# RMS-norm scale moved from the operands to the results, operand parts double-buffered, expert outputs combined in two column halves

## The edit

The norm's gain stays in the operands, but its per-token factor 1/sqrt(ms + eps) leaves them: `aH` and `aL` are made straight from `hT` and the gain, tile by tile as each `hT` tile is final, and the factor multiplies the results (the v rows by a per-partition scalar, gate and up by a row tile). For q and k, which are normed per head again, the factor cancels but for the inner eps: GpSimd adds eps*(ms + eps) to their squares ahead of the head mean. `aH` and `aL` exist twice, inside the shared work area. x arrives in single tiles with their own semaphores, the first weight piece after two of them. The expert outputs, their DRAM rows, the reload and the final combination are split into two halves of 512 columns, and the down pieces come in an order that ends the first half three pieces early.

```diff
-DOWN = [(0, 0), (1, 0), (0, 1), (1, 1), (2, 0), (2, 1), (3, 0), (3, 1)]
+DOWN = [(0, 0), (2, 0), (0, 1), (1, 0), (1, 1), (2, 1), (3, 0), (3, 1)]
...
-        y_rows = nc.dram_tensor("y_rows", [2 * TM + 1, D], F32).ap()
+        y_rows = [nc.dram_tensor(f"y_rows{hf}", [2 * TM + 1, D // 2], F32).ap() for hf in range(2)]
+        PARTS = 2 * KD * T
+        AREA = 2 * FCH * T + PARTS
+        parts_at = [0, AREA - PARTS]
+        aH = [place(f"aH{x}", o, [P, KD, T], F32R)[0] for x, o in enumerate(parts_at)]
+        aL = [place(f"aL{x}", o + KD * T, [P, KD, T], F32R)[0] for x, o in enumerate(parts_at)]
...
 # SyncE
-            for k in range(KD):
-                sp.dma_start(hT[:, k, :], xT[:, k, :]).then_inc(x_loaded, 16)
+            load_x(0)
+            load_x(1)
             for l in range(DEPTH):
                 for i in range(4):
                     load(w_vf[l, i], AT["v", l] + i)
+                    if l == 0 and i == 0:
+                        for k in range(2, KD):
+                            load_x(k)
...
-            sp.wait_ge(rows_stored, 1)
-            for x in range(NT):
-                sp.dma_start(y12[:, x, :], y_rows[1 + 2 * P * x:1 + 2 * P * (x + 1), :]...
+                        for hf in range(2):
+                            sp.wait_ge(my_stored[hf], (r * E + E) * 16)
+                            for x in range(NT):
+                                sp.dma_start(y12[hf][:, x, :], y_rows[hf][1 + 2 * P * x:1 + 2 * P * (x + 1), :]...
...
 # GpSimd
+                def add_eps(x):
+                    i = l * SQ_PER_LAYER + KD + x
+                    pool.wait_ge(em_ready, l + 1)
+                    pool.wait_ge(sq_ready, i + 1)
+                    nc.gpsimd.tensor_tensor(sq[:, i % 2, :], sq[:, i % 2, :], eps_ms, ALU.add).then_inc(sqe_ready, 1)
...
-                pool.wait_ge(my_copied, n * 2 + 2)
-                nc.gpsimd.indirect_dma_start(out=y_rows[:, :], ... in_=yev[:, :], ...).then_inc(my_stored, 16)
+                for hf in range(2):
+                    pool.wait_ge(my_copied[hf], n + 1)
+                    nc.gpsimd.indirect_dma_start(out=y_rows[hf][:, :], ... in_=yev[:, 512 * hf:512 * hf + 512], ...
+                        ).then_inc(my_stored[hf], 16)
...
 # TensorE
-            first_mean()
...
+                        if i == 3 and x == 0:
+                            pe.wait_ge(sq_used, l * SQ_PER_LAYER + KD)
+                            for y, (s0, _) in enumerate(QT):
+                                col = mm(bank[0][:, 400 + E * y:400 + E * y + E], sqsum[:, s0:s0 + P], mean[:, 0:E], start=True, stop=True)
+                            col.then_inc(mean_done, 1)
...
 # head_mean
-                    pe.wait_ge(sq_ready, i + 1)
+                    pe.wait_ge(sqe_ready, l * NCOL + x + 1)
...
+                    if x == 0:
+                        pe.wait_ge(vb_copied, 4 * l + 3)
+                        norm(l, 0)
...
-                if l < DEPTH - 1:
-                    norm(l, 1)
 # dense chunk
+                            if it is None and c + w == 0:
+                                norm(l, 1)
...
 # ScalarE
-            def norm_rest(l, w):
-                A(rt[:, 0, :], bank[2][:, 0:T], ACT.Sqrt, bias=eps_col[:, 0:1]).then_inc(root_ready, 1)
-                for k in range(KD if 2 * l + w < 3 else 0):
-                    act.wait_ge(a_ready, (2 * l + w) * KD + k + 1)
-                    A(aH[:, k, :], aT[:, k, :], ACT.Copy).then_inc(aH_ready, 1)
+            def part_high(i, k):
+                g0 = PC["g_ffn" if i % 2 else "g_attn"]
+                A(aH[(i + 1) // 2][:, k, :], hT[:, k, :], ACT.Copy, scale=par[:, g0 + k:g0 + k + 1]).then_inc(aH_ready, 1)
...
+            for k in range(KD):
+                act.wait_ge(x_loaded[k], 16)
+                part_high(0, k)
+                if k % 2 and k // 2 < SPL:
+                    split_high(k // 2)
+                square(k, hT[:, k, :])
...
-        A(v_tok[0:r, i, 0:VHALF], bank[i][0:r, 0:VHALF], ACT.Copy)
+        A(v_tok[l][0:r, i, 0:VHALF], bank[i][0:r, 0:VHALF], ACT.Copy, scale=rsc[0:r, i, 0:1])
...
                     norm_square(l, 1, m)
+                    if l < DEPTH - 1:
+                        part_high(2 * l + 1, m)
...
 # VectorE
-            def norm(l, w):
-                V.reciprocal(rs[:, 0, :], rt[:, 0, :]).then_inc(recip_ready, 1)
-                for k in range(KD):
-                    V.scalar_tensor_tensor(aT[:, k, :], hT[:, k, :], par[:, g0 + k:g0 + k + 1], rs[:, 0, :],
-                                           ALU.mult, ALU.mult).then_inc(a_ready, 1)
+            def part_low(i, k):
+                dve.wait_ge(aH_ready, i * KD + k + 1)
+                V.scalar_tensor_tensor(aL[(i + 1) // 2][:, k, :], hT[:, k, :], par[:, g0 + k:g0 + k + 1],
+                                       aH[(i + 1) // 2][:, k, :].bitcast(F32), ALU.mult, ALU.subtract).then_inc(aL_ready, 1)
...
 # dense chunk
+                        V.tensor_tensor(sq[:, c % 2, :], bank[2 * (c % 2)][:, 0:T], rs[:, 0, :], ALU.mult).then_inc(gs_ready, 1)
+                        up = rt[:, c % 2, :]
+                        V.tensor_tensor(up, bank[2 * (c % 2) + 1][:, 0:T], rs[:, 0, :], ALU.mult).then_inc(us_ready, 1)
+                        split_low(p + 1 + SPL, it, 2 * CBODY)
                         V.tensor_tensor(high, sq[:, c % 2, :], up, ALU.mult).then_inc(hH_ready, 1)
-                        V.tensor_tensor(rt[:, c % 2, :], sq[:, c % 2, :], up, ALU.mult).then_inc(htmp_ready, 1)
-                        split_low(p + 1 + SPL, it, 2 * CBODY)
+                        V.tensor_tensor(up, sq[:, c % 2, :], up, ALU.mult).then_inc(htmp_ready, 1)
...
+            for hf in range(2):
+                for x in range(NT):
+                    V.scalar_tensor_tensor(out, y[:, x, 0:512], gcol[:, x:x + 1], bank[YB[x][hf]][:, :], ALU.mult, ALU.add)
+                    V.scalar_tensor_tensor(out, y[:, x, 512:1024], gcol[:, NT + x:NT + x + 1], out, ALU.mult, ALU.add)
```

More of the change, by code:

```diff
@@ L279, in build @@
         aT, _ = place("aT", 0, [P, KD, T])
[L281 to L294, removed]
+        (qk, qbd, v_tok, vb_tok, NFp, NFs, clf_sb, lbd, kc, vc, ksw, vsw, nf_pmt, osm) = ([None] * DEPTH for _ in range(14))
+        for l in range(DEPTH):
+            _o = PARTS if l == 0 else 0
+            qk[l], _o = place(f"qk{l}", _o, [P, NCOL, T])
+            qbd[l], _o = place(f"qbd{l}", _o, [P, 8, 256])
+            v_tok[l], _o = place(f"v_tok{l}", _o, [P, 4, 512])
+            vb_tok[l], _o = place(f"vb_tok{l}", _o, [P, 4, P])
+            NFp[l], _o = place(f"NFp{l}", _o, [P, TP])
+            NFs[l], _o = place(f"NFs{l}", _o, [P, 384])
+            clf_sb[l], _o = place(f"clf_sb{l}", _o, [P, 2, 64])
+            lbd[l], _o = place(f"lbd{l}", _o, [P, 64])
+            kc[l], _o = place(f"kc{l}", _o, [P, 2048])
+            vc[l], _o = place(f"vc{l}", _o, [P, 2048])
+            ksw[l], _o = place(f"ksw{l}", _o, [P, 1024])
+            vsw[l], _o = place(f"vsw{l}", _o, [P, 1024])
+            nf_pmt[l], _o = place(f"nf_pmt{l}", _o, [P, 2 * TP])
+            osm[l], _o = place(f"osm{l}", _o, [P, 256])
         hidH, _o = place("hidH", 0, [P, FCH * T], F32R)
@@ L394, in build @@
         msilu_ready, mh_ready, mhT_done = sem("msilu_ready"), sem("mh_ready"), sem("mhT_done")
[L395 to L398, removed]
+        my_copied, my_stored = ([sem(f"{x}{hf}") for hf in range(2)] for x in ("my_copied", "my_stored"))
+        y12_loaded = [[sem(f"y12_loaded{hf}{x}") for x in range(NT)] for hf in range(2)]
+        hT_done, y_half, y_ready, y_out = (sem(x) for x in ("hT_done", "y_half", "y_ready", "y_out"))
         SB = [4, 5, 6, 2]
@@ L606, in _ @@
                 pool.wait_ge(qbd_zeroed, l + 1)
-                for x, c in enumerate(COLS):
+                def add_eps(x):
[3 more added lines that the diff above has]
+                    nc.gpsimd.tensor_tensor(sq[:, i % 2, :], sq[:, i % 2, :], eps_ms, ALU.add).then_inc(sqe_ready, 1)
+                add_eps(0)
+                add_eps(1)
+                for x, c in enumerate(COLS):
+                    if x + 2 < NCOL:
+                        if x and (COLS[x - 1] < 4 or COLS[x - 1] > 8):
+                            pool.wait_ge(qbd_ready, 8 * l + sum(y < 4 or y > 8 for y in COLS[:x]))
+                        add_eps(x + 2)
+                    pool.wait_ge(sqe_ready, l * NCOL + min(x + 3, NCOL))
                     pool.wait_ge(col_done, l * NCOL + x + 1)
                     if c < 4 or c > 8:
-                        dst = qbd[:, c if c < 4 else c - 5, :].rearrange("p (b h q) -> p b h q", b=BS, h=2)
+                        dst = qbd[l][:, c if c < 4 else c - 5, :].rearrange("p (b h q) -> p b h q", b=BS, h=2)
                         for h2 in range(2):
@@ L695, in act_split, with all_features @@
             def act_split(i, k):
-                pe.wait_ge(aL_ready[k % 2], i * (KD // 2) + k // 2 + 1)
-            def all_features(out, p, it=None, per=0, norm_i=None, t0=0):
```

(87 more changed lines are left out.)

260 lines of the change are left out of this document (122 added, 138 removed).

## The program it belongs to

```python
def _rmsnorm(x, g):
    return x * lax.rsqrt(mean(x * x, axis=-1, keepdims=True) + EPS) * g

for l in range(2):
    a = _rmsnorm(h, g_attn[l])
    q_a, k_a, v_a, logf, q_b, k_b, v_b = _project(a, w_in[l], b_f[l], ...)  # q, k: _rmsnorm per head of 64
    y_a = _fox_attention(...)            # 8 heads, log-forget bias
    y_b = _swa_sink_attention(...)       # 8 query heads, 2 key/value heads, window 128
    h = h + concat(y_a, y_b) @ w_out[l]
    c = _rmsnorm(h, g_ffn[l])
    if l == 0:
        h = h + (silu(c @ w_gate) * (c @ w_up)) @ w_down          # width 2816
    else:                                                         # top 2 of 8 experts, width 1408
        h = h + sum(gate[:, e] * ((silu(c @ we_gate[e]) * (c @ we_up[e])) @ we_down[e]) for e in range(8))
```

## Where the time went without the edit

| | |
|---|---|
| median of 3 runs | 1381.1 us (1367.31 to 1388.88) |
| profiled execution, its own time | 1376.74 us |
| its span | 1374.9 us, mean granted TensorE clock 0.892 |
| TensorE (PE) busy | 1258.0 us, 91% |
| VectorE (DVE), ScalarE (ACT), GpSimd (POOL) busy | 816.5, 644.3, 209.8 us |
| HBM read, written | 235.22 MB, 11.68 MB |

### One profiled run, no edit

One profiled execution on the slowest core, in us unless ns is written; L12 is line 12 of the kernel. 1 busy time (PEld: TensorE's weight loads), 2 busy tenths in 40 slices (PEclk: granted clock), 3 DMA queues, 4 the chain that ended last, 5 costly groups with the idle time before them and its releaser, 6 DMA issues.

```text
span 1374.9 us, 20549 instructions
## 1 busy us (share of the span) xinstructions
PE 1258.0 (91%) x7480; PEld 1108.4 (81%) x7480; DVE 816.5 (59%) x1195; ACT 644.3 (47%) x1051; POOL 209.8 (15%) x243
## 2 busy tenths in 40 slices
PE   4998999997999998996999788897999999999992
PEld 2996555576999998996998444696999999999992
DVE  3388444425544443333378653344988888888883
ACT  3343433323322222222243453334788788788870
POOL 2111323213000000112121342230010011011000
PEclk8999556568999999998999896896999999999996
DMA  4351003403233334332162023235999999999973
GB/s 180 129 218 60 20 5 124 162 20 103 93 118 114 122 122 148 108 121 88 46 242 79 24 74 131 87 141 207 336 375 358 378 376 354 375 381 354 368 289 148
DMA packets 57327, 246.71 MB, mean 179 GB/s; under 512 B 7168, under 2 KB 10832, under 8 KB 54832
## 3 DMA queue, kind: packets, MB, share of 16 engines
q1 hardware_dynamic: 52768, 232.78, 46.8%
q0 software_dynamic: 4064, 11.52, 2.2%
q10 hardware_dynamic: 432, 1.57, 0.3%
HBM read 235.22 MB, written 11.68 MB: 180 GB/s over the span
## 4 chain that ended last, share of the span: by engine, by line
PE 79%; DVE 6%; ACT 6%; DMA 4%; issue 3%; POOL 1%; SPq 0%; ACTq 0%; POOLq 0%; DVEq 0%
PE bank L685 21%; PE bank L687 20%; PE bank L686 20%; PE bank L789 4%; PE bank L768 3%; PE bank L736 3%; ACT WH L444 2%; DMA nf_pmt<-nf_rows 2%; PE bank L804 1%; PE bank L756 1%; PE bank L752 1%; DVE WL L450 1%; PE bank L843 1%; PE bank L798 1%; DVE rs L1336 1%
## 5 line engine op out<-in xcount | busy, mean ns | idle before, releaser
L450 DVE TENSOR_TENSOR WL<-raw,WH 128x1024 fp32r<-128x1024 f32 (+3 forms) x206 | 298.6, 1453 | 206.0 <-ACT WH L444 204.3
L444 ACT ACTIVATE WH<-raw 128x1024 fp32r<-128x1024 f32 (+3 forms) x206 | 255.3, 1243 | 331.6 <-PE bank L687 331.6
L685 PE MATMUL bank<-aH,WH 128*128 128x400 f32 (+1 forms) x688 | 246.0, 358 | 9.8 <-POOL aL L577 6.8
L686 PE MATMUL bank<-aL,WH 128*128 128x400 f32 (+1 forms) x688 | 238.9, 347 | 0.0
L687 PE MATMUL bank<-aH,WL 128*128 128x400 f32 (+1 forms) x688 | 238.8, 347 | 0.0
L685 PE MATMUL bank<-WH,xTH 128*128 128x352 f32 x512 | 169.3, 331 | 4.0 <-DVE WL L450 2.0
L450 DVE TENSOR_TENSOR WL<-raw_more,WH 128x1408 fp32r<-128x1408 f32 (+1 forms) x96 | 155.1, 1623 | 23.5 <-ACT WH L444 22.7
L687 PE MATMUL bank<-WH,xTL 128*128 128x352 f32 x512 | 165.4, 323 | 0.0
L686 PE MATMUL bank<-WL,xTH 128*128 128x352 f32 x512 | 165.0, 322 | 0.0
L444 ACT ACTIVATE WH<-raw_more 128x1408 fp32r<-128x1408 f32 (+1 forms) x96 | 131.9, 1382 | 32.9 <-PE bank L687 32.9
L685 PEld LDWEIGHTS bank<-aH,WH 128*128 128x128 f32 x688 | 130.7, 190 | 16.5 <-issue 7.4
(11 more groups left out here) (203 smaller groups left out, 1992.2 us busy)
## 6 DMA issues: line engine op xcount, KB each, us to landing
raw<-w_egu SPq DMA_DIRECT2D x64, 704.0 KB, 5.8
raw_more<-w_egu SPq DMA_DIRECT2D x64, 704.0 KB, 6.1
raw<-w_gu SPq DMA_DIRECT2D x44, 512.0 KB, 3.5
raw<-w_col SPq DMA_DIRECT2D x26, 512.0 KB, 3.8
raw<-w_ed SPq DMA_DIRECT2D x16, 768.0 KB, 6.9
raw_more<-w_ed SPq DMA_DIRECT2D x16, 768.0 KB, 6.2
raw<-w_d SPq DMA_DIRECT2D x16, 704.0 KB, 4.0
raw<-w_ed SPq DMA_DIRECT2D x16, 640.0 KB, 7.1
```

The costliest lines, as they stand in the source:

```text
L444: nc.scalar.activation(WH[:, p % SPL, 0:w], landing(p), ACT.Copy).then_inc(hi_ready, 1)
L450: nc.vector.tensor_tensor(WL[:, p % SPL, 0:w], landing(p), WH[:, p % SPL, 0:w].bitcast(F32), ALU.subtract).then_inc(lo_ready, 1)
L685: mm(out, aw[0], bw[0], start=start, stop=False)
L686: mm(out, aw[0], bw[1], start=False, stop=False)
```

## A guess before measuring

TensorE was taken to bound the kernel almost everywhere (busy 91% of the span), with gains only where it stands still. The terms sum to minus 42, from 1381.1 to 1339 us, set to 1338 for the profiled execution; range 1320 to 1357.

## Timing with the edit

The kernel now needs 3.0% less time.

The changed kernel takes 1334.88 us (median of 3 runs, 1331.89 to 1337.07), against 1381.1 us before. The ratio is 0.9695 with a 95% interval of 0.9644 to 0.9745. The profiled execution took 1331.89 us with a span of 1330.1 us and a mean granted clock of 0.904, against 1376.74, 1374.9 and 0.892 before: 44.8 us less.

What follows compares the result with a forecast made beforehand.

Steps and rivals of the forecast that it cites:

- The start: Before the first projection: first matmul needs two x tiles, gained parts, one split weight piece, at 11 to 12 us; minus 16.
- The norms in the middle and ahead of layer 1: Around 325 to 345 and 640 to 680 us: stalls shrink to 1 or 2 us, slow restart mostly goes; minus 12, minus 13.
- The tail: Behind the last matmul: only half of store (3.2 us), reload (5.1 us) and combining is left; minus 6.
- The eps additions: Before each layer's last head mean: a GpSimd addition of a 128x400 tile, 1.65 us on the path; plus 3.3 together.
- The dense hidden chunk: Extra scaling of the last dense hidden chunk, added on the path; plus 1.5 us.
- The strongest way to the other side: Second attention stage also at half speed: some 35 us back, about 1373 us, no change; chance 0.08 for within 2%.

## Review

### Why the prediction was right, and where its terms were off

**The outcome.** 1338 us were forecast, between 1320 and 1357, and 1334.88 were measured. The main cause is that three norms no longer stand between TensorE and its next projection. A norm's scale needs the sum over all eight tiles, then a mean, a root and a reciprocal; a gain doesn't. With only the gain in the operands, their parts are made tile by tile under the matmuls before. When the old order was put back, the norm in the middle gave back 11.5 us in its stage, and the two outer ones, in a second run that also loaded the small table first, 12.1 and 14.2 us; together 37.8 of the 44.8 us between the two profiled spans. With the old output part put back the two stages of the experts took 5.2 us more. If these add up, which no run with all of them at once has tested, 1.8 us of the 44.8 are left, of the size of the 1.3 us by which an attention stage differs whose work the change leaves as it is. That the sum came within 3 us of the span's difference is luck in part: the terms below are off by up to 2.5 us, both ways, and launches of one kernel scatter by more.

**The start (forecast minus 16).** The size was right. The first projection matmul was expected at 11 to 12 us instead of 27.9 and came at 11.19. Reading off which inputs the first matmul needs (two tiles, the gains, one weight piece) was enough. The order of the loads is the small part of it: with that alone put back the first matmul started at 13.56 us, 2.4 us later.

**The norms in the middle and ahead of layer 1 (minus 12 and minus 13).** Measured 13.4 us in the first stage; in the second, 13.4 us as well once the dense down projection, which took 2.1 us longer, is taken out. One reading behind these terms was wrong: the prediction set 17.3 us of waits for the low parts beside the two norms, but 8.1 of them were at the start and 9.2 ahead of layer 1; in the middle TensorE waited 3.35 us for the sum and 6.2 us for GpSimd's low parts. The windows, which these terms also use, were read rightly. Both parts of the argument held: the stall, and the slow restart behind it. With the old order in the middle and TensorE kept busy by matmuls of no use, the clock stayed at 1.00 and 3.1 of the 11.5 us came back. The Trainium skill, TensorE: Matmul & The Clock Gate, section "What's actually happening", says that the throttled state is the default and that activity releases it; this case agrees: 0.59 with the old order over 15 us at that place, 1.00 with the waits filled. The skill's rule alone doesn't give the size: most of the loss was the wait itself (about 8 us), which no clock returns.

**The tail (minus 6).** The term was too large: 3.85 us in the two traces, 3.6 when only this part was put back. The first reload behind the last store and the combination became shorter (5.2 to 4.1 us and 8.0 to 4.8 us), and so did the passage from the store's landing to the first reload, from 1.4 us to nothing, as SyncE now waits for the store itself and not for GpSimd's word of it. But the prediction let the store shrink as well, and it grew: from 3.21 us for 1024 columns to 5.43 us for 512. The store of the first half in the same kernel separates two causes. It was issued at 1303.67 us and had landed when its reload was issued at 1307.10, so 512 columns took 3.4 us with little else on the DMA engines: halving the bytes took nothing off. The second store ran beside the reload of the first half, with the DMA engines busy for 93% of the time, and took 2.0 us more. The windows of the two stores (the seventh number behind the length is the DMA share):

```profile
1303.67:1307.10 3.43, 3.13 (x27) 2.93 (x25) 0.71 (x2) 0.00 (x0) 1.30 (x1) 1.00 0.15 54
1308.38:1313.82 5.44, 1.59 (x15) 1.35 (x13) 3.02 (x5) 0.00 (x0) 0.98 (x1) 0.89 0.93 354
```

The Trainium skill, DMA: Bandwidth & Descriptors, section "Anatomy of one DMA — SWDGE (gpsimd) path", gives about 2.0 us of a DMA issued from GpSimd, as this store is, as fixed cost, which halving the bytes doesn't touch; the trace agrees in the direction, with 3.4 us for 512 columns against 3.21 us for 1024, but doesn't show how the time divides.

**The eps additions (plus 3.3).** The step that failed: "before the last head mean of each layer" was read as on the path. The mean is, but VectorE isn't free to use it: two reciprocals of 2.64 us and a multiplication between them stand in a row there, with the additions and without. Without them this stretch took 8.12 us instead of 8.18. The price of one was too high as well: 1.05 us and not 1.65. They cost something at a place that the prediction didn't look at, ahead of the first head mean of a layer, where TensorE waits 0.8 us for one. Leaving them out made the projections of layer 0 shorter by 1.3 us and the stage up to the last reciprocal of layer 1 by 1.1 us, together 2.4 us where the prediction had 3.3. Layer 0's projections had grown by 2.4 us; what makes up the other 1.1 (the means that the deferred factor needs are in that stretch) wasn't tried. An error in the place was thus nearly made good by a cost left out.

**The dense hidden chunk (plus 1.5).** TensorE's wait for the last low part of the hidden values (`hidL`) grew from 3.7 to 4.8 us, and the down projection behind it from 97.3 to 98.2 us with the slower restart: together with what leads up to the wait, 100.8 to 102.9 us, so 2.1 instead of 1.5. The two VectorE operations more in each dense chunk did fit its idle time, as forecast: the time from one weight copy to the next is 4.37 us before and after.

**Not foreseen.** The prediction saw nothing to be gained through the experts, but they became 2.45 us shorter. With the old output part put back 1.6 us of it were gone, so most of it belongs to that part; which of its pieces does it (the order of the down pieces, or the plain copies in place of interleaved ones) was not tried.

**The strongest way to the other side** was an attention stage that runs at half clock for reasons outside the program's order. That the time there varies is so, but none of the profiled executions comes near the 35 us that were named: the second attention stage took 125.1 to 138.7 us, and the first 150.0 to 164.0.

### What to carry to other kernels

A factor that is constant along the contraction can be taken out of the operands, which takes its whole chain of reductions out from between two matmul stages; what the chain costs is the wait plus the slow restart behind it, and both are read from the windows around it. An added operation is priced at the engine that consumes its result: if that engine is busy there anyway, the addition is free, and the place to look for its cost is where the consumer waits. In a tail of dependent transfers, splitting in halves shortens the computing, but a small store not at all (3.4 us for 512 columns, 3.21 for 1024), and the first half's reload runs against the second half's store.

### What the runs showed of the hardware

The granted clock in the attention stages differs from execution to execution, and with it the time. The code of these stages is the same in all these kernels (720 matmuls in layer 1, at most one of them missing from a record). Here are the windows of layer 1's attention, of the changed kernel, then of the one with TensorE kept busy in the middle, then of the one without the eps additions:

```profile
719.00:844.00 125.00, 107.91 (x720) 60.37 (x720) 62.39 (x242) 55.13 (x224) 43.17 (x50) 0.81 0.24 86
```

```profile
718.00:856.00 138.00, 122.94 (x719) 68.41 (x720) 62.56 (x243) 55.20 (x223) 43.16 (x50) 0.68 0.23 78
```

```profile
721.00:859.00 138.00, 124.86 (x719) 69.22 (x720) 62.16 (x242) 55.13 (x223) 43.17 (x50) 0.67 0.23 78
```

The busy times of VectorE, ScalarE and GpSimd agree within 0.5 us; only TensorE's grows, by 15 to 17 us, as its granted clock falls from 0.81 to 0.67. These are means: in every trace each stretch is at full clock or at half, nothing between. It isn't the kernel: the unchanged kernel by itself took 1386.0 us in an execution with a mean clock of 0.882, and 1367.7 us in one with 0.904. These stages leave TensorE short gaps between small matmuls, and in all the traces the clock falls there at times and at others not. What decides it in one execution wasn't tried. For the comparison it means that a difference of 10 us between two launches can be attention alone. The profiled executions of before and after happened to be alike in it (159.8 and 126.4 us in the two attention stages against 159.7 and 125.1), so that their stages can be compared as they stand.
